# Block choice and prompt compression among the last projections, one sample unit per slot, and the scaling shared by key group

### Which function is being tuned?

```python
u_b, u_in, q, r_cmp, r_sel, r_win, g_n, g_b = mixer_front(h, w_mix_in, pos)   # projections, rope
kc, vc, kb, vb = key_summaries(r_cmp, r_sel, ...)                      # chunks of 16 rows -> one key, one value
...
s = einsum(q, kc) * scale; p_cmp = softmax(where(m, s, NEG)) * m; o_cmp = p_cmp @ vc
imp = einsum('btghn,nj->btgj', p_cmp, cmp_to_sel)                             # weight of each block of 64 rows
score = where(forced, BIG, where(valid, imp, -BIG))
_, idx = top_k(score, min(16, n_sel))                                         # sample: 16 of 33 blocks
o_sel = attention over the chosen blocks;  o_win = attention over the last 512 rows
return gates[0] * o_cmp + gates[1] * o_sel + gates[2] * o_win
```

### What does the change do?

The sample's queries, scores, sums and ranks are placed behind projection units 15 to 21, in banks 4 and 5, for which units 16 to 22 use three pairs of banks in place of four. The mask is one matmul instead of eight. The prompt's chunks are copied from `kv` by ScalarE, not read back and turned, and the compression runs ahead of the first sample keys, its weights loaded behind the convolution, into gaps of the split weights and the temporaries, ahead of one projection's weights. Two sample units, not three, lie ahead of the loop, which has eight slots instead of seven. GpSimd scales group 0, VectorE group 1. The new keys' copies are split between ScalarE and VectorE from the first unit on.

```diff
-        RING = keys_of(0) + [("sc", 0), ("xc", 0), ("xc", 1)] + keys_of(1) + [("pt", 0), ("sc", 1), ("pv", 0), ("hid",),
-                                                                          ("pt", 1), ("pv", 1)]
-        RING += keys_of(2) + [("kc",), ("sc", 2), ("cs", 0), ("cs", 1), ("pt", 2), ("pv", 2)] + keys_of(3)
+        RING = [("hid",)] + keys_of(0) + [("sc", 0)] + keys_of(1) + [("pt", 0), ("sc", 1), ("pv", 0), ("pt", 1), ("pv", 1),
+                                                                  ("kc",), ("cs", 0), ("cs", 1)] + keys_of(2)
...
@@ sync
             for m in range(12):
                 n = L_M1 + m
+                if m == 9:
+                    sp.wait_ge(vcl_done, 4)
+                    sp.dma_start(tie3[:], a["c_tie"]).then_inc(tie_loaded, 16)
...
+                    for q in range(4):
+                        sp.dma_start(w1pk[q][:, :, :], w1v[0][:, 4 * q:4 * q + 4, :]).then_inc(w1p_loaded[0], 16)
+                    sp.dma_start(w1pv[:, :, :], w1v[1]).then_inc(w1p_loaded[1], 16)
                 slot_free(n)
...
-            sp.dma_start(xcp[:], a["cmp_kv_prompt"].rearrange("l b (t s) c h d -> (l b t) s (c h d)", s=CH))\
-                .then_inc(xcp_loaded, 16)
@@ gpsimd
             def scaled(p):
 
-                for n, (g, i) in enumerate(((0, 3), (1, 3), (0, 2), (1, 2), (0, 1), (0, 0))):
-                    if n == 2 and p < 6:
-                        pool.wait_ge(ring_full, full("pv", p + 2))
-                        gather(GB[p % 2], 1, p + 2, gb_loaded[p % 2])
-                    if n in (0, 2):
-                        pool.wait_ge(fct_ready, 2 * p + 1 + n // 2)
-                    v = sm[:, g, i * (i + 1) // 2 * P:(i + 1) * (i + 2) // 2 * P]
-                    pool.tensor_scalar(v, v, fct[:, g, i:i + 1], None, ALU.mult).then_inc(big_p, 1)
+                for i in range(QT - 1, -1, -1):
+                    if i == 2 and 1 <= p < 7:
+                        pool.wait_ge(ring_full, full("pv", p + 1))
+                        gather(GB[(p + 1) % 2], 1, p + 1, gb_loaded[(p + 1) % 2])
+                    if i >= 2:
+                        pool.wait_ge(fct_ready, 2 * p + 4 - i)
+                    v = sm[:, 0, i * (i + 1) // 2 * P:(i + 1) * (i + 2) // 2 * P]
+                    pool.tensor_scalar(v, v, fct[:, 0, i:i + 1], None, ALU.mult).then_inc(big_p, 1)
@@ scalar
+                if t == 18:
+                    act.wait_ge(kvc_ready, 1)
...
+                                ins = act.activation(xtp[kk][HD * r:HD * (r + 1), :, g, :], src, ACT.Copy)
...
-            for p in range(7):
+            for p in range(8):
                 turned(p, range(4))
-                sample_exp(p + 3)
+                sample_exp(p + 2)
...
@@ vector
+            queries()
+            rope(kv[:, 3, :], 16)
+            maxima()
+            scaled(kv[:, 0, :], 17)
...
+            normalised()
+            rope(kv[:, 4, :], 18)
+            sums()
+            scaled(kv[:, 1, :], 19)
+            ranks()
+            rope(kv[:, 5, :], 20)
+            chosen()
+            scaled(kv[:, 2, :], 21)
...
-            def factors(p):
+            def factors(p, first=None):
...
                     tt(fct[:, :, lo_:hi_], fct[:, :, lo_:hi_], gate[:, :, lo_:hi_], ALU.mult).then_inc(fct_ready, 1)
-                dve.wait_ge(fct_ready, 2 * p + 2)
-                for i in (1, 0):
-                    v = sm[:, 1, i * (i + 1) // 2 * P:(i + 1) * (i + 2) // 2 * P]
-                    ts(v, v, fct[:, 1, i:i + 1], None, ALU.mult).then_inc(big_pd, 1)
+                    dve.wait_ge(fct_ready, 2 * p + n + 1)
+                    if n and first is not None:
+                        sample_values(first)
+                    for i in ((3,), (2, 1, 0))[n]:
+                        v = sm[:, 1, i * (i + 1) // 2 * P:(i + 1) * (i + 2) // 2 * P]
+                        ts(v, v, fct[:, 1, i:i + 1], None, ALU.mult).then_inc(big_pd, 1)
...
-            for p in range(7):
-                sample_scores(p + 3)
-                big_scores(p + 1)
-                factors(p + 1)
-                sample_values(p + 3)
-                if p < 6:
-                    keys(p + 4, (1, 3))
+            for p in range(8):
+                sample_scores(p + 2)
+                if p < 7:
+                    big_scores(p + 1)
+                    factors(p + 1, p + 2)
+                    keys(p + 3, (1, 3))
+                else:
+                    sample_values(p + 2)
@@ tensor
+            for t in range(16, 23):
                 unit(U_M1 + t, xh, xl)
+                if t == 16:
+                    pe.wait_ge(acc_free, group(U_M1 + 12) + 1)
+                    pe.wait_ge(qp_ready, 1)
...
+                if t == 18:
+                    pe.wait_ge(pcn_ready, 1)
...
+                if t == 19:
+                    pe.wait_ge(pcs_ready, 1)
...
+            pe.wait_ge(selb_ready, 1)
+            pe.matmul(bank[:, 4, 0:DB * NSEL], glane[:, :], rkb[:, :, :].rearrange("a b n -> a (b n)"), start=True, stop=True)\
+                .then_inc(mask_done, 1)
...
-                    pe.wait_ge(*((big_p, 6 * p + (1, 2, 3, 4, 6)[e]) if e < 5 else (big_pd, 2 * p + 2)))
+                    pe.wait_ge((big_p, big_pd)[g], 4 * p + (1, 2, 4)[e // 2])
...
-            for p in range(7):
+            for p in range(8):
                 turns(p, range(3))
-                sample_scores(p + 3)
+                sample_scores(p + 2)
                 turns(p, range(3, 6))
-                scores(p + 1, (3, 2, 0))
+                if p < 7:
+                    scores(p + 1, (3, 2, 0))
...
-            turns(7, range(3))
+            out = bank[:, 0, :]
             pe.wait_ge(big_rd, 64)
...
             m3(0)
-            turns(7, range(3, 6))
...
-            values(7)
-            cmp_values(3)
```

More of the change, by code:

```diff
@@ L241, in build @@
         scr16 = at("scr16", W0 + 73344, [16, NSEL])
-        oacc = at("oacc", W0 + 33792, [P, DB + 2, P])
+        part = [at("part0", W0 + 32768, [P, 4, P]), at("part1", W0 + 36864, [P, 4, P]), at("part2", T0 + 10752, [P, 2, P])]
         kt = at("kt", W0 + 38912, [P, 4, SEQ])
@@ L251, in build @@
         pT = at("pT", W0 + 69632, [P, 4, P])
[L252 to L260, removed]
+        w1pk = [at(f"w1pk{n}", off, [P, 4, P]) for n, off in enumerate((W0 + 40960, W0 + 59392, W0 + 65536, T0 + 12480))]
+        w1pv = at("w1pv", T0, [P, 16, P])
+        g8 = at("g8", W0 + 36352, [DB, 64])
+        shp = [at(f"shp{k}", W0 + 35840 + 256 * k, [P, KVH, PCH]) for k in range(2)]
+        xtp = [at(f"xtp{k}", W0 + (47104, 53248)[k], [P, 8, KVH, PCH]) for k in range(2)]
         trow = at("trow", T0 + 4 * CHB, [10, DCV])
@@ L407, in stat, with part_of @@
             return DB + v if v < 2 else v - 2
+        def part_of(k):
+            return part[k // 4][:, k % 4, :]
         block = ctx.enter_context(nc.Block())
@@ L496, in _ @@
             window(1)
[L497 to L500, removed]
             def store(nm, pair, done):
@@ L831, in _ @@
                     act.activation(vch[:, c, :], tmp[2 + c % 2][:, :], ACT.Copy).then_inc(vch_done, 1)
+                if t == 16:
+                    act.wait_ge(sc_nm, 1)
+                    for w in range(2):
+                        act.activation(scs[:, w, :], bank[:, 4, w * P:w * P + NCMP], ACT.Exp, bias=mx2[:, 2 + w:3 + w], scale=SCALE,
+                                       accum_out=lc[:, w:w + 1]).then_inc(sc_exp, 1)
+                if t == 18:
+                    act.wait_ge(kvc_ready, 1)
+                    for kk in range(2):
+                        for r in range(2):
+                            for g in range(KVH):
+                                src = kv[HD * g:HD * (g + 1), 3 - 3 * kk, 0:SEQ].rearrange("p (c s r) -> p r s c", s=8, r=2)[:, r]
+                                ins = act.activation(xtp[kk][HD * r:HD * (r + 1), :, g, :], src, ACT.Copy)
+                    ins.then_inc(xtp_ready, 1)
             act.wait_ge(acc_free, group(U_M3 - 1) + 1)
@@ L836, in _ @@
                 act.wait_ge(tp_done, t + 1)
-                act.activation(rows[:, :, t, :], bank[:, 2 * t:2 * t + 2, :].rearrange("p a b -> p (a b)")[:, 0:3 * ROW]
+                act.activation(rows[:, :, t, :], bank[:, (0, 2, 6, 0)[t]:(0, 2, 6, 0)[t] + 2, :].rearrange("p a b -> p (a b)")[:, 0:3 * ROW]
                                .rearrange("p (e n) -> p e n", n=P), ACT.Copy).then_inc(tp_ev, 1)
             act.wait_ge(tp_done, 5)
-            act.activation(srows[:, :], bank[0:DB, 0:2, :].rearrange("p a b -> p (a b)")[:, 0:3 * ROW], ACT.Copy).then_inc(tp_ev, 1)
+            act.activation(srows[:, :], bank[0:DB, 2:4, :].rearrange("p a b -> p (a b)")[:, 0:3 * ROW], ACT.Copy).then_inc(tp_ev, 1)
             act.wait_ge(tp_done, 6)
-            act.activation(trow[:, :], bank[0:10, 2, :], ACT.Copy).then_inc(tp_ev, 1)
+            act.activation(trow[:, :], bank[0:10, 6, :], ACT.Copy).then_inc(tp_ev, 1)
             act.wait_ge(tp_done, 7)
[L844 to L850, removed]
```

(235 more changed lines are left out.)

148 lines of the change are left out of this document (54 added, 94 removed).

### What did one profiled run look like?

The page is one execution under the profiler, slowest core; times in us unless marked ns, Lnnn a source line. Parts: engine busy times, 40 slices in busy tenths (PEclk is TensorE's granted clock), DMA queues, the critical chain, the costliest instruction groups (busy, mean ns, idle before and its releaser), DMA issues.

```text
span 1444.1 us, 27266 instructions
## 1 busy us (share of the span) xinstructions
PE 1390.6 (96%) x11592; PEld 1338.0 (93%) x11592; DVE 613.2 (42%) x920; ACT 519.9 (36%) x803; POOL 566.7 (39%) x290
## 2 busy tenths in 40 slices
PE   7999999999999999999788889998999999999998
PEld 7999999999999999998655569998999999999997
DVE  4677242330224473494366532123853331023362
ACT  5667532221222322222366643323243431122221
POOL 4330344453344434340044635443444454344440
PEclk9999999999999999999789999999999999999999
DMA  8531133322223442325443313223222232133311
GB/s 306 192 116 59 61 100 102 117 88 77 69 87 101 160 146 88 88 61 162 134 144 149 141 50 103 88 87 116 89 88 88 87 131 74 61 99 101 110 37 59
DMA packets 114882, 152.22 MB, mean 105 GB/s; under 512 B 4614, under 2 KB 109290, under 8 KB 112676
## 3 DMA queue, kind: packets, MB, share of 16 engines
q1 hardware_dynamic: 112284, 117.70, 25.5%
q0 software_dynamic: 2304, 33.56, 6.2%
q10 hardware_dynamic: 232, 0.09, 0.0%
HBM read 147.57 MB, written 7.95 MB: 108 GB/s over the span
## 4 chain that ended last, share of the span: by engine, by line
PE 90%; DVE 3%; POOL 3%; ACT 2%; DMA 1%; issue 1%; SPq 0%; ACTq 0%; DVEq 0%
PE bank L1607 74%; PE bank L1549 6%; PE bank L1483 5%; POOL sm L662 2%; PE bank L1702 1%; PE bank L1501 1%; DVE sm L1305 1%; PE bank L1804 1%; PE bank L1729 0%; DMA w<-w_cmpk 0%; ACT sm L888 0%; DVE tmp L1057 0%; POOL GB L576 0%; PE bank L1758 0%; ACT yr L1007 0%
## 5 line engine op out<-in xcount | busy, mean ns | idle before, releaser
L585 POOL TENSOR_TENSOR wlo<-raw,whi 128x1024 fp32r<-128x1024 f32 (+3 forms) x182 | 457.8, 2517 | 647.6 <-ACT whi L706 636.9
L706 ACT ACTIVATE whi<-raw 128x1024 fp32r<-128x1024 f32 (+3 forms) x183 | 196.4, 1076 | 676.4 <-PE bank L1607 670.1
L1607 PE MATMUL bank<-xh,whi 128*128 128x260 f32 (+1 forms) x2032 | 411.8, 284 | 0.5 <-DVE vcS L1033 0.4
L1607 PE MATMUL bank<-xh,wlo 128*128 128x260 f32 (+1 forms) x2032 | 410.8, 284 | 0.0
L1607 PE MATMUL bank<-xl,whi 128*128 128x260 f32 (+1 forms) x2032 | 410.4, 284 | 0.0
L1607 PEld LDWEIGHTS bank<-xh,whi 128*128 128x128 f32 (+1 forms) x2032 | 314.2, 189 | 1.5 <-DVE xl L1064 0.5
L1607 PEld LDWEIGHTS bank<-xh,wlo 128*128 128x128 f32 (+1 forms) x2032 | 313.7, 189 | 0.3
L1607 PEld LDWEIGHTS bank<-xl,whi 128*128 128x128 f32 (+1 forms) x2032 | 313.2, 189 | 0.3
L1116 DVE TENSOR_TENSOR tmp<-bank,rr 128x520 f32<-128x520 f32 x88 | 61.6, 700 | 284.1 <-PE bank L1607 283.6
L1607 PE MATMUL bank<-hl,whi 128*128 128x260 f32 x704 | 142.1, 283 | 0.0
L1607 PE MATMUL bank<-hh,wlo 128*128 128x260 f32 x704 | 141.8, 283 | 0.0
(11 more groups left out here) (319 smaller groups left out, 1749.4 us busy)
## 6 DMA issues: line engine op xcount, KB each, us to landing
raw<-ffn_w_gate SPq DMA_DIRECT2D x22, 1024.0 KB, 5.3
raw<-ffn_w_up SPq DMA_DIRECT2D x22, 1024.0 KB, 5.2
raw<-w_mix_in SPq DMA_DIRECT2D x17, 1024.0 KB, 5.0
raw<-ffn_w_down SPq DMA_DIRECT2D x8, 1536.0 KB, 6.6
raw<-ffn_w_down SPq DMA_DIRECT2D x8, 1280.0 KB, 5.8
GB<-state_win_kv SPq DMA_DIRECT2D x8, 512.0 KB, 5.5
raw<-w_mix_out SPq DMA_DIRECT2D x4, 1024.0 KB, 5.1
win_kv_sample<-state_win_kv SPq DMA_DIRECT2D x1, 4088.0 KB
```

Of the source, the lines that this page charges most:

```text
L585: pool.tensor_tensor(tile(wlo, w, k, u), raw_tile(u), tile(whi, w, k, u).bitcast(F32), ALU.subtract)\
L706: act.activation(dst, src, ACT.Copy).then_inc(hi_done, 1)
L1607: ins = pe.matmul(acc(g)[0:m, h, :], w[:, u % WS, c, 0:m], x[:, c, h * HT:(h + 1) * HT], start=(c == 0 and n == 0), stop=(c == k - 1 and n ...
```

### What were the times without the change?

| what | value |
|---|---|
| time, median of 3 runs | 1446.33 us (1446.19 to 1446.55) |
| profiled execution, its own time | 1445.9 us |
| span of the profile | 1444.1 us |
| busy: TensorE / VectorE / ScalarE / GpSimd | 1390.6 / 613.2 / 519.9 / 566.7 us |
| mixer's last seven projection units | about 641 to 677.6 us |
| mixer behind the projections, to the loop of slots | 677.6 to about 744 us, granted clock 0.82 |
| last unit's start behind the attention | 862.6 us |

### Did it help?

About level: a run takes 0.32% less time than it did.

The changed kernel takes 1441.79 us (median of 13 runs, 1438.79 to 1445.63) against 1446.74 us for the kernel before in 13 runs (1443.92 to 1449.31): a ratio of 0.9968, 95% interval 0.9957 to 0.9979, about 5 us faster. 1433 us were forecast, with 1423 to 1440 as the range. The profiled execution took 1443.14 us, with a span of 1441.3 us.

The account below looks back on a forecast made before the run. TensorE was taken to bound the projections, busy all 36.6 us of the last seven units. Preamble, small matmuls, slots and end summed as -17 + 2.5 - 2.5 + 4 = -13, so 1433 us, range 1423 to 1440.

Parts of the forecast that it names:

- The preamble's gain: Ahead of the loop: ranking off the path, compression partly filling a wait, third sample unit moved out; 17 us less.
- The compression's 64 passes: Ahead of the first keys: 7.3 us, partly filling the wait for the newest window rows, outlasting it by about 3.
- The projections: Last seven units: ranking adds about 12 us to VectorE's 21.9, which fits, and about 2.5 us of matmuls to TensorE.
- The rival named for a slower kernel: Compression weights hold TensorE 8 us, slots stretch 1 us each, ring waits take preamble gain: about 1450 us; slower 0.05.
- The slots: In the loop, second factors to third turn: 14.3 us for 14.8, a gain of 2.5 us over six slots.
- GpSimd's scaling: In each loop slot: its 3.10 + 3.94 us halves, while VectorE's scaling grows by about 2 us.
- The mechanism named: In each slot: VectorE's key copies, 0.69 us each, which free banks for the next turns, come behind its added scaling.
- The end: Eighth slot gets a sample unit's exponential, turn and values, first gate unit follows its merge: about 4 us more.

### Why the forecast had the direction right and the gain too large

The kernel became about 5 us faster (ratio 0.9968, interval 0.9957 to 0.9979) where 13 us were forecast, and the time lies above the range given. The main cause: the ranking, moved among the last projections, was put where VectorE is late. TensorE stood 6.77 us behind projection unit 16 for the sample's queries, and then ran about 4.5 us at 1.2 GHz, so that the projections ended 10.8 us later in the trace. With the ranking's steps put behind later units and the compression's weights behind the projection's loads, the standstill and the lower clock were gone, and the kernel's ratio fell from 0.9968 to 0.9914, by 0.0054 or about 8 us.

- **The preamble's gain, put at 17 us: right, and somewhat more.** From the projections' end to the first scores of slot 1 the trace went from 67.10 to 47.25 us, 19.85 less. The ranking is no longer in the chain of waits, the prompt's rows are not read back, and one sample unit fewer is ahead of the slots; what each of the three gave was not measured apart. The compression's 64 passes (7.29 us) do delay the first keys, as expected.
- **The projections, put at +2.5 us for the ranking's small matmuls: this step failed,** as they ended 10.8 us later. The argument was that VectorE, busy for 21.9 of the last 36.6 us, had room for 12 us more. Room it had; but the stretch was taken as a whole, and at its start VectorE was behind. The convolution kept it until 628, four rotations of the queries until 647.9, while TensorE was through unit 16 at 643.7. Before the change this lag cost nothing: TensorE, with four pairs of banks to run ahead in, was busy for the whole 36.6 us. The new matmuls in TensorE's program, which read the rotated queries, made it wait out the lag. Of the 10.8 us, 6.77 are this wait, 13.33 - 2 x 5.74 = 1.85 the lower clock in the next two units, 1.08 the new score matmuls at that clock, 0.22 + 0.17 the ranking's other matmuls there, and 0.74 a wait for a pair of banks, of which there are now three. So the small matmuls themselves took about 1.5 us, less than the 2.5 put for them; the waits and the clock, put at nothing, took the rest.
- **The rival named for a slower kernel was half right.** It had the compression's weights, queued ahead of a projection load, hold TensorE for 8 us. The load was indeed late, and ScalarE waited 12.11 us for it, but its split was there before TensorE, standing for the queries, came to use it. Loading those weights later, alone, left a wait of 5.0 us for the queries and a ratio of 0.9966. The late load harmed in another way: it moved GpSimd's splits into the time of VectorE's query copies, which went from 0.38 to 2.06 us, and to 4.29 us with the ranking alone moved. That kernel got no further than a ratio of 0.9941, and 0.9914 when the weights were loaded later as well, with the copies at 0.39 us.
- **The slots, put at 14.3 us for 14.8: right for four of six, wrong for the sum.** Four slots took 14.36 to 14.43 us. Two, in which TensorE's clock fell behind a wait, took 16.83 and 15.99, so the six lost 2.1 us where 2.5 us of gain were forecast. In three other profiled executions with the same slots the six took 88.9 us, 0.5 us over the kernel before: how much the slots lost varied with the clock, and none of the four executions shows the gain. GpSimd's scaling did not halve, as the forecast had it: it kept four of its six tiles and went from 3.10 + 3.94 to 1.86 + 2.94 us in the slot read. VectorE's went from 0.89 to 0.49 + 1.84 us, 1.4 us more where about 2 were put. The mechanism named, VectorE's key copies behind its larger share of the scaling, was the right one: with these copies ahead of the three small tiles a slot behind the first took 13.3 us, the six 80.54 instead of 90.47, all at full clock, and the kernel's ratio was 0.9902. With the scaling alone put back on GpSimd as before, the six came to 88.9 us.
- **The end, from the eighth slot to the next full unit, put at +4 us: right in size,** 4.11 us. The reasons given, the eighth slot's sample unit and the gate unit behind the merge, were not measured apart.

Put right, the forecast's sum is -19.9 + 10.8 + 2.1 + 4.1 = -2.9 us, which is the difference of the two profiled spans (2.8 us). The medians differ by 5 us, as the profiled execution is 1.4 us above its kernel's median; with 0.5 us for the slots, as in the three other executions, the sum would be -4.5 us, an estimate.

### What carries over to other kernels?

Work that an in-order engine takes over has to fit at the place where its results are read, not only in the share of time that the engine has free: look up in the timeline how far it lags behind there. Where two engines share a task, first put the copies that free a third engine's buffers, then the share. And a load put ahead of another in a queue is paid for not only by its reader, but by what the later work then runs beside.

### What was not expected of the hardware?

- Two copies of 64x32 elements on VectorE took 0.38 us in the kernel before, 2.06 us beside the last of three splits on GpSimd and 4.29 us beside the last two of four, and both times ended within 0.3 us of a split's end (650.34 and 650.10, 654.96 and 654.91). With the splits moved out of their way they took 0.38 and 0.39 us. The Trainium skill's page "SBUF — State Buffer", section "Who interferes with whom", has a VectorE instruction in a two-port mode, which a copy can enter, and GpSimd contend for a shared port pair: whoever issues first holds it for the whole instruction, and the other blocks fully. By that rule a copy of any size in such a mode can cost what is left of a split, and these ends agree with it.
- In three of the six slots a wait of 0.90 to 0.91 us was followed by one of 1.07 to 1.08 us; behind two of these pairs TensorE went to the lower clock (granted 0.66 and 0.72 over the 5 and 6 us around it), behind the third not. With the key copies ahead of the tiles, one execution had the lower clock (granted 0.50) for all of 700 to 710 us, though TensorE was busy throughout and for 9.64 of the 10 us ahead of it. The 13 runs of one kernel spread by 5 to 7 us. In those of the changed kernel the granted clock goes with the time, 0.988 in the three fastest (1438.79 to 1440.69 us) and 0.982 to 0.983 in the three slowest (1445.38 to 1445.63 us). In 15 runs of the kernel before the order is looser (1446.12 us at 0.979, 1451.77 us at 0.981), so the clock need not be all of it.
